# Rebuilding the prologue and moving value transposes, low halves and ring steps in a two-layer decoder kernel

### What does this kernel compute?

```python
def self_decoder_layer(x, mem, ...):
    proj = rmsnorm(x, norm_attn) @ w_in                       # 1024 x 2560
    q_sb, k_sb, v_sb, q_mem = jnp.split(proj, ...)
    o_sb = stick_breaking_attention(q_sb, k_sb, v_sb)         # 12 heads of 64
    o_mem = memory_branch(q_mem, mem, norm_mem, w_mem_kv)     # 4 heads, 256 memory tokens
    x = x + jnp.concatenate([o_sb, o_mem], axis=-1) @ w_out
    return x + conv_ffn(rmsnorm(x, norm_ffn), ffn_up, ffn_conv, ffn_down)

def cross_decoder_layer(x, k_sh, v_sh, mem, ...):
    proj = rmsnorm(x, norm_attn) @ w_in
    q_dil, q_mem = jnp.split(proj, [DIL_WIDTH], axis=-1)
    # three groups (window, dilation) of 4 heads over the shared k_sh, v_sh, combined by denominators
    o_mem = memory_branch(q_mem, mem, norm_mem, w_mem_kv)
    x = x + jnp.concatenate([o_dil, o_mem], axis=-1) @ w_out
    return x + conv_ffn(rmsnorm(x, norm_ffn), ffn_up, ffn_conv, ffn_down)

def memory_branch(q_mem, mem, norm_mem, w_mem_kv):
    k_m, v_m = jnp.split(rmsnorm(mem, norm_mem) @ w_mem_kv, 2, axis=-1)
    # full softmax over the memory tokens

def conv_ffn(x, w_up, w_conv, w_down):                        # 1024 -> 2 x 2816 -> 1024
    u = x @ w_up                                              # then a causal depthwise conv of width 3
    a, g = jnp.split(c, 2, axis=-1)
    return (jax.nn.silu(g) * a) @ w_down
```

### What does the change do?

The prologue loads the identity and negative ones first, then the memory in two row blocks, then weights; x comes in two column halves, the other constants after it, and the gains and conv tables are issued from ScalarE. The transposed memory gets a place of its own for each of its eight blocks, in four banks, instead of three banks in turn, its halves are made layer by layer (the first twelve ahead of the tiles, four between the first two), and the halves of x are made straight from the transposes in PSUM. The last memory value is transposed inside the first query tile. The value transposes of layer A come right behind the fill of their slot. In pass two of both output projections the low half of block x - 1 is made behind the addition of block x, ahead of the ring step. The ring step of the third tile of both FFNs and of the third layer-B tile comes ahead of the rms chain.

```diff
...
         m_nat = hT[:, 0:4, :].rearrange("p k t -> p (k t)").rearrange("p (t d) -> p t d", t=2)
-        m_junk = hT[:, 4:8, :].rearrange("p k t -> p (k t)").rearrange("p (t d) -> p t d", t=2)
+        m_junk = [sq[:].rearrange("p b t -> p (b t)"), hT[:, 4:6, :].rearrange("p k t -> p (k t)")]
+        TAB = banks[5]
+        MT = [(banks[2], banks[3], OB, TR)[k // 2][:, M * (k % 2):M * (k % 2) + M] for k in range(KT)]
+        YM = [0, 2, 1, 3, 4, 6, 5, 7] + [4, 6, 5, 7, 0, 2, 1, 3]
         qkf = af[:, 0:512]
...
         def _(sp):
-            sp.dma_start(cs[:], cst[:, CS_FROM:C_ALL]).then_inc(ld_cst, 16)
-            sp.dma_start(cst_nat, cst[:, 0:C_R]).then_inc(ld_cst, 16)
-            sp.dma_start(m_nat, mem[0].rearrange("(t p) d -> p t d", p=P)).then_inc(ld_mem, 16)
-            for i, g in enumerate((a_norm_attn[0], a_norm_mem[0], a_norm_ffn[0], kv_norm, b_norm_attn[0],
-                                   b_norm_mem[0], b_norm_ffn[0])):
-                sp.dma_start(gv[8 * i:8 * i + 8, :], g.rearrange("(k p) -> k p", p=P)).then_inc(ld_g, 16)
-            for dst, src in ((cw_nat, a_ffn_conv[0]), (cw2_nat, b_ffn_conv[0])):
-                sp.dma_start(dst[0:2 * FT, 0:3 * P].rearrange("f (t p) -> f t p", t=3),
-                             src.rearrange("t (f p) -> f t p", p=P)).then_inc(ld_cw, 16)
+            sp.dma_start(cs[:, 0:2 * P], cst[:, CS_FROM:CS_FROM + 2 * P]).then_inc(ld_id, 16)
+            for t in range(2):
+                sp.dma_start(m_nat[:, t, :], mem[0, P * t:P * (t + 1), :]).then_inc(ld_mem[t], 16)
...
                 if n == 2:
-                    sp.dma_start(x_nat, x[0].rearrange("(t p) d -> p t d", p=P)).then_inc(ld_x, 16)
+                    for hf in range(2):
+                        sp.dma_start(x_nat[:, :, half(hf)],
+                                     x[0, :, half(hf)].rearrange("(t p) d -> p t d", p=P)).then_inc(ld_x[hf], 16)
+                if n == 3:
+                    sp.dma_start(cst_nat, cst[:, 0:C_R]).then_inc(ld_cst, 16)
+                    sp.dma_start(cs[:, 2 * P:C_ALL - CS_FROM], cst[:, CS_FROM + 2 * P:C_ALL]).then_inc(ld_cst, 16)
                 load(n, n, tile_source(n))
...
+            def high_x(k):
+                act.wait_ge(x_tr, k + 1)
+                nc.scalar.activation(y_hi[:, k, :], banks[4 + k % 2][:], ACT.Copy, scale=gain(G_A, k)).then_inc(yhi, 1)
+            def square_x(k):
+                act.wait_ge(h_ready, k + 1)
+                if k >= 2:
+                    act.wait_ge(ss_add, k - 1)
+                nc.scalar.activation(sq[:, k % 2, :], hT[:, k, :], ACT.Square).then_inc(sq_done, 1)
             def rms(e):
...
+            for i, g in enumerate((a_norm_attn[0], a_norm_mem[0], a_norm_ffn[0], kv_norm, b_norm_attn[0],
+                                   b_norm_mem[0], b_norm_ffn[0])):
+                act.dma_start(gv[8 * i:8 * i + 8, :], g.rearrange("(k p) -> k p", p=P)).then_inc(ld_g, 16)
+            for dst, src in ((cw_nat, a_ffn_conv[0]), (cw2_nat, b_ffn_conv[0])):
+                act.dma_start(dst[0:2 * FT, 0:3 * P].rearrange("f (t p) -> f t p", t=3),
+                              src.rearrange("t (f p) -> f t p", p=P)).then_inc(ld_cw, 16)
             nc.scalar.preload_act_table_set("natural_log_exp_and_others")
-            act.wait_ge(ld_cst, 32)
-            nc.scalar.activation(cr[:], cst_nat, ACT.Copy).then_inc(cr_ready, 1)
-            act.wait_ge(ld_mem, 16)
-            act.wait_ge(cr_ready, 1)
             for t in range(2):
-                nc.scalar.activation(m_junk[:, t, :], m_nat[:, t, :], ACT.Square, accum_out=st[:, t:t + 1]).then_inc(m_sq, 1)
+                act.wait_ge(ld_mem[t], 16)
+                nc.scalar.activation(m_junk[t], m_nat[:, t, :], ACT.Square, accum_out=st[:, t:t + 1]).then_inc(m_sq, 1)
             act.wait_ge(m_var, 1)
...
             act.wait_ge(tab_tr, 1)
-            link(nc.scalar.activation(gains[:], TR[:, 0:56], ACT.Copy))
-            nc.scalar.activation(conv[:], TR[:, 64:64 + 264], ACT.Copy).then_inc(tab_ready, 1)
+            link(nc.scalar.activation(gains[:], TAB[:, 0:56], ACT.Copy))
+            nc.scalar.activation(conv[:], TAB[:, 64:64 + 264], ACT.Copy).then_inc(tab_ready, 1)
+            def mem_high(i):
+                l, k = i // KT, YM[i]
+                act.wait_ge(m_tr, k // 2 + 1)
+                same_bank = [j for j in range(i) if YM[j] // 2 == k // 2]
+                if same_bank:
+                    act.wait_ge(ym_lo, same_bank[-1] + 1)
+                nc.scalar.activation(ym[:, l, 0, k, :], MT[k], ACT.Copy, scale=gain((G_MA, G_MB)[l], k)).then_inc(ym_hi, 1)
             ring(0)
-            ring(1)
-            for k in range(KT):
-                act.wait_ge(m_tr, k + 1)
-                for l, g in ((0, G_MA), (1, G_MB)):
-                    nc.scalar.activation(ym[:, l, 0, k, :], YM_BANK[k % 3][:, 0:M], ACT.Copy,
-                                         scale=gain(g, k)).then_inc(ym_hi, 1)
+            for i in range(12):
+                mem_high(i)
+                if i == 3:
+                    ring(1)
...
                 l, f = divmod(n, 4)
+                if n:
+                    high_x(n)
                 ring(n + 2)
...
                     mem_v_high(mem_value(n - 1))
-                absorb(0, n)
+                if n == 0:
+                    high_x(0)
+                square_x(n)
+                if n < 2:
+                    mem_high(2 * n + 12)
+                    mem_high(2 * n + 13)
+                if n == 3:
+                    act.wait_ge(ld_cst, 32)
+                    nc.scalar.activation(cr[:], cst_nat, ACT.Copy).then_inc(cr_ready, 1)
...
+            mem_v_high(3)
             ring(N_QMA + 2)
-            mem_v_high(3)
             rms(0)
...
                     nc.scalar.activation(wf[:, u % 2, 0:n], ZB[u % 5][:, 0:n], ACT.Exp).then_inc(w_exp, 1)
-                for j in v_due(ATT_FILL, t - 1) if t else ():
+                fill_events(ATT_FILL[t])
+                for j in v_due(ATT_FILL, t):
                     pair_v_high(j)
-                fill_events(ATT_FILL[t])
                 for q, k in OUT_SLOT.get(t, ()):
...
-                    ring(n + 2, m + 2, turn)
+                    if not (isinstance(n, int) and n == n_up):
+                        ring(n + 2, m + 2, turn)
                     act.wait_ge(evicted, n + 1 - 22 * l)
...
                 t2 = (3 * l + 2) * 2 * FT
+                ring(n_up + 2)
                 rms(2 * l + 1)
...
+            ring(N_QMB + 2)
             rms(2)
             for f in range(2):
-                ring(N_QMB + f + 2)
+                if f:
+                    ring(N_QMB + f + 2)
                 qk_high(14 + f, qmB[:, 0, f, :], 1)
...
             dve.wait_ge(tab_ready, 1)
+            def mem_low(i):
+                l, k = i // KT, YM[i]
+                dve.wait_ge(ym_hi, i + 1)
+                nc.vector.scalar_tensor_tensor(out=ym[:, l, 1, k, :], in0=MT[k], scalar=gain((G_MA, G_MB)[l], k),
+                                               in1=ym[:, l, 0, k, :].bitcast(F32), op0=ALU.mult,
+                                               op1=ALU.subtract).then_inc(ym_lo, 1)
             ring(0)
-            for k in range(KT):
-                for l, g in ((0, G_MA), (1, G_MB)):
-                    dve.wait_ge(ym_hi, 2 * k + l + 1)
-                    if l == 0:
-                        dve.wait_ge(ym_hi, 2 * k + 2)
-                    nc.vector.scalar_tensor_tensor(out=ym[:, l, 1, k, :], in0=YM_BANK[k % 3][:, 0:M],
-                                                   scalar=gain(g, k), in1=ym[:, l, 0, k, :].bitcast(F32),
-                                                   op0=ALU.mult, op1=ALU.subtract).then_inc(ym_lo, 1)
-                if k == 1:
+            for i in range(12):
+                mem_low(i)
+                if i == 5:
                     ring(1)
...
             def x_tile(n):
-                dve.wait_ge(x_tr, n + 1)
+                dve.wait_ge(yhi, n + 1)
+                nc.vector.scalar_tensor_tensor(out=y_lo[:, n, :], in0=banks[4 + n % 2][:], scalar=gain(G_A, n),
+                                               in1=y_hi[:, n, :].bitcast(F32), op0=ALU.mult,
+                                               op1=ALU.subtract).then_inc(ylo, 1)
+                if n == 6:
+                    dve.wait_ge(cr_ready, 1)
                 nc.vector.tensor_copy(hT[:, n, :], banks[4 + n % 2][:]).then_inc(h_ready, 1)
...
                 if n == 0:
-                    dve.wait_ge(m_tr, KT)
                     x_tile(0)
-                absorb_low(0, n)
+                if n < 2:
+                    mem_low(2 * n + 12)
+                    mem_low(2 * n + 13)
...
+            mem_v_low(3)
             ring(N_QMA + 2)
-            mem_v_low(3)
             rms(0)
...
                     nc.vector.engine_nop().then_inc(evicted, 1)
+                if u and x:
+                    absorb_low(1, x - 1)
+                if x % 2:
```

(59 more changed lines are left out.)

### What did one profiled run look like?

The page is one execution under the profiler, slowest core; times in us unless marked ns, Lnnn a source line. Parts: engine busy times, 40 slices in busy tenths (PEclk is TensorE's granted clock), DMA queues, the critical chain, the costliest instruction groups (busy, mean ns, idle before and its releaser), DMA issues.

```text
span 1257.6 us, 16992 instructions
## 1 busy us (share of the span) xinstructions
PE 1213.7 (97%) x5975; PEld 997.6 (79%) x5975; DVE 809.1 (64%) x1251; ACT 556.0 (44%) x918; POOL 100.9 (8%) x133
## 2 busy tenths in 40 slices
PE   4899999999999999999999999999999999999998
PEld 3777887787788888878887878778788888878886
DVE  4866666667777777752247776877777777774226
ACT  5545665554444444441235553534544444442222
POOL 0300333333000000000002000001100000000000
PEclk9999999999999999999999999999999999999999
DMA  7421211212333333322250122122233333333552
GB/s 228 127 67 51 65 52 36 67 49 69 89 96 100 100 100 91 94 99 101 89 162 27 58 67 83 53 68 67 84 101 100 100 93 91 100 112 96 130 142 72
DMA packets 175701, 112.51 MB, mean 89 GB/s; under 512 B 20062, under 2 KB 167838, under 8 KB 175646
## 3 DMA queue, kind: packets, MB, share of 16 engines
q1 hardware_dynamic: 175646, 111.79, 29.9%
HBM read 107.58 MB, written 2.10 MB: 87 GB/s over the span
## 4 chain that ended last, share of the span: by engine, by line
PE 78%; DVE 10%; issue 5%; ACT 4%; POOL 2%; DMA 1%; DVEq 0%; SPq 0%; POOLq 0%; ACTq 0%
PE bank L1361 16%; PE bank L1362 16%; PE bank L1363 16%; PE bank L1648 8%; PE bank L1675 8%; DVE w_lo L893 2%; PE bank L1661 2%; DVE y_lo L899 2%; PE bank L1688 2%; ACT w_hi L584 1%; PE bank L1455 1%; POOL ar L564 1%; PE bank L1476 1%; PE bank L1788 1%; POOL ar L542 1%
## 5 line engine op out<-in xcount | busy, mean ns | idle before, releaser
L1361 PE MATMUL bank<-y_hi,w_hi 128*128 128x512 f32 x928 | 366.8, 395 | 8.4 <-DVEq L1033 3.9
L1363 PE MATMUL bank<-y_hi,w_lo 128*128 128x512 f32 x928 | 361.9, 390 | 0.0
L1362 PE MATMUL bank<-y_lo,w_hi 128*128 128x512 f32 x928 | 361.7, 390 | 0.0
L893 DVE TENSOR_TENSOR w_lo<-raw,w_hi 128x1024 fp32r<-128x1024 f32 x188 | 232.3, 1235 | 157.7 <-ACT w_hi L584 154.2
L584 ACT ACTIVATE w_hi<-raw 128x1024 fp32r<-128x1024 f32 x186 | 196.3, 1055 | 278.4 <-PE bank L1363 133.6
L1361 PEld LDWEIGHTS bank<-y_hi,w_hi 128*128 128x128 f32 x928 | 174.5, 188 | 49.4 <-issue 9.7
L1363 PEld LDWEIGHTS bank<-y_hi,w_lo 128*128 128x128 f32 x928 | 174.4, 188 | 36.8
L1362 PEld LDWEIGHTS bank<-y_lo,w_hi 128*128 128x128 f32 x928 | 174.6, 188 | 36.1 <-issue 1.2
L1648 PE MATMUL bank<-ar,w_hi 128*128 (+1 forms) x288 | 88.8, 389 | 0.8 <-DVE af L1125 0.8
L753 ACT ACTIVATE af<-af,conv 128x512 f32<-128x512 f32 x88 | 63.0, 716 | 35.8 <-DVE af L1125 35.8
L1675 PE MATMUL bank<-w_hi,ar 128*128 128x512 f32 x288 | 77.1, 389 | 0.8 <-DVE af L1125 0.8
(11 more groups left out here) (200 smaller groups left out, 1619.2 us busy)
## 6 DMA issues: line engine op xcount, KB each, us to landing
raw<-in_a_ffn_up SPq DMA_DIRECT2D x44, 512.0 KB, 3.8
raw<-in_b_ffn_up SPq DMA_DIRECT2D x44, 512.0 KB, 3.8
raw<-in_a_ffn_down SPq DMA_DIRECT2D x22, 512.0 KB, 3.2
raw<-in_b_ffn_down SPq DMA_DIRECT2D x22, 512.0 KB, 3.7
raw<-in_a_w_in SPq DMA_DIRECT2D x20, 512.0 KB, 3.8
raw<-in_w_kv_shared SPq DMA_DIRECT2D x12, 512.0 KB, 3.8
raw<-in_a_w_out SPq DMA_DIRECT2D x8, 512.0 KB, 3.5
raw<-in_b_w_in SPq DMA_DIRECT2D x8, 512.0 KB, 3.8
```

What stands on the lines that cost most here:

```text
L893: nc.vector.tensor_tensor(w_lo[:, m % SPLIT, :], raw[:, m % RAW, :], w_hi[:, m % SPLIT, :].bitcast(F32), ALU.subtract).then_inc(lo_done, 1)
L1361: mm(bank, w[0], y[0][:, k, :], start=(k == 0), stop=False)
L1362: mm(bank, w[0], y[1][:, k, :], start=False, stop=False)
L1363: last = mm(bank, w[1], y[0][:, k, :], start=False, stop=(k == KT - 1))
```

### What were the times without the change?

| | before |
|---|---|
| median of 3 runs | 1259.08 us (1258.56 to 1260.86) |
| the profiled execution | 1259.37 us, span 1257.6 us |
| PE busy | 1213.7 us, 97% |
| DVE busy | 809.1 us, 64% |
| ACT busy | 556.0 us, 44% |
| POOL busy | 100.9 us, 8% |
| DMA | 112.51 MB, mean 89 GB/s |

### Faster or slower?

Faster: a run takes 1.4% less time than it did.

The changed kernel takes 1241.60 us (median of 4 runs, 1241.32 to 1241.92) against 1258.82 us (median of 4 runs) for the kernel before on the same chip, 17.2 us less by the medians; the recorded ratio of the runs is 0.9858, with a 95% interval of 0.9846 to 0.9869. The span of the profiled execution is 1239.7 us.

A forecast was written before the change was run, and what follows sets the result against it. The prediction took TensorE, busy for 97% of the span, to bound the kernel. Its terms 3.5 + 3.5 + 3.5 + 2.7 + 3 + 2 = 18.2 us, less 1.5, gave 1242.4 us, range 1235 to 1250.

The forecast's parts named there:

- The prologue: Start of the kernel, before layer A's attention: four terms of 3.5, 3.5, 3.5 and 2.7 us.
- Earlier start: Prologue start: memory rows behind 128 KB instead of 960 KB, tables from another queue, about 3.5 us sooner.
- Halves without ping-pong: Prologue, before the first tile: sixteen memory halves no longer share three banks, a quarter deferred, 3.5 us.
- Tiles paced by VectorE: Prologue, eight tiles near 4 us: PSUM halves save some 0.8 us each, capped by TensorE's 3.4 us; 3.5 us.
- Last memory value: Prologue: the wait of 2.7 us for the last memory value goes.
- The value transposes of layer A ahead of the attention work of their slot: Layer A's attention: three waits, 3.9 us in all, for the bank a value transpose held should go, say 3 us.
- The ring steps ahead of the rms chain: Behind the rms chain: three waits for w_lo, 3.9 us in all, become smaller, about 2 us.
- The low halves made one block later in the output projections: Pass two of both output projections: the lagged low halves give under 0.5 us, not in the sum.
- The 1.5 us taken off for stalls that move: Whole kernel: 1.5 us deducted from the sum because the order on in-order engines gets tighter.

### Why the prediction came out right in time and wrong in its terms

The time was forecast as 1242.4 us and measured as 1241.60, but two large errors cancelled. The main cause of the 17.2 us (1258.82 to 1241.60) is that TensorE, which bounds the kernel, waits less for VectorE: from 75 us on its listed waits (0.2 us and more) fell from 15.7 to 7.3 us, and the prologue, where it waits for halves and for the last memory value, ends 7.7 us sooner. The gain is a sum of four nearly independent parts, each measured by putting it back alone: the old prologue costs 7.1 us (1248.73), the old place of layer A's value transposes 4.2 (1245.79), the ring steps (the halves of the next weight tile) behind the rms chain 3.2 (1244.76), and the low halves of both output projections without their lag 2.8 (1244.36). Each is good to about 1 us, as the changed kernel was not run side by side with them. That the errors cancelled to 0.8 us is luck.

- **The prologue, forecast as 3.5 + 3.5 + 3.5 + 2.7 = 13.2 us, gave 7.1.** This is the step that failed.
  - *Earlier start, 3.5.* The memory rows are loaded first. The forecast followed the memory load on the chain and took the tables for free. The memory does come sooner (first memory transpose at 12.1 instead of 15.3 us), but ScalarE and VectorE start on the halves when the gains are there, and the tables landed at 11.2 us instead of 12.0, a difference that is smaller than the spread between executions (10.3 to 12.0 us with the old loads). ScalarE stood idle for 3.0 us until the transposed tables were there. With only the loads put back in the old order the kernel took 1242.33 us, 0.7 more, which is within the error of 1 us. A chain shows one of two paths that are close, and the shorter one becomes the limit.
  - *Halves without ping-pong, 3.5.* Each memory block has its own place, so that its transposes no longer wait until an earlier block's halves are made, and a quarter of the halves is deferred. TensorE finished its transposes of the memory at 15.7 instead of 22.8 us, but that was TensorE running ahead. The lead measured on VectorE was 4.6 us behind the first memory tile, where the two terms together had 7.0, and 2.9 one tile later: the sixteen low halves are in VectorE's queue in any order. Making all sixteen ahead of the tiles took 1242.67 us, 1.1 more, so the deferral itself was a gain. The own places were not taken back alone; some 2 us of the 7.1 are left for them.
  - *Tiles paced by VectorE, 3.5.* The halves of x are made straight from PSUM. The forecast took the pace of the eight memory tiles from VectorE, close to 4 us each, against 3.4 us of work on TensorE. The saving on VectorE was right: the eight low halves fell from 1544 to 746 ns each, 6.4 us in all. The pace was not: in the old kernel TensorE went through the second to the eighth of these tiles in 25.0 us, 3.6 each, and waited only 1.7 us in all; in the new one they took 26.4 us with 2.3 us of waits. So VectorE had fallen behind without stopping TensorE all the way, and only what reached the end of the tiles and the query tile counted. With the halves of x made from SBUF again the kernel took 1243.31 us, 1.7 more, or 2.3 when the start of the loads is left out. The 3.5 does not come out of its own figures either, as 8 times 0.6 is 4.8.
  - *Last memory value, 2.7.* Its transposes moved into the first query tile, so that the sum of squares behind that tile no longer waits for it. With the transposes behind the tile again the kernel took 1244.41 us, 2.8 more. The size is right, the account was not complete, and that the size fits is partly luck: TensorE's granted clock was also lower behind the wait (0.66 between 56 and 61 us, half speed from 58 to 60), which the forecast left out. The first query tile without the transpose in it ended 1.4 us sooner, which offsets about as much, and 1.0 us of the wait stayed in the new kernel. The Trainium skill, page TensorE: Matmul & The Clock Gate, section "Part 1: The HAM clock gate (the "warmup" mystery)", has the throttled state as the default that activity releases; the trace agrees, with 0.66 behind a wait of 2.7 us and 1.00 in the same stretch without the wait.
- **The value transposes of layer A ahead of the attention work of their slot, forecast as 3 us, gave 4.2.** The row read was the right one, and it gave what was forecast: TensorE's three waits for the held bank were 3.9 us in all, and one of 1.0 us is left, so 2.9 went. The rest are smaller waits that the forecast left out; with the old place 0.7 us of them came back (0.4 behind TensorE's own sequencer, 0.3 on ScalarE).
- **The ring steps ahead of the rms chain, forecast as 2 us, gave 3.2.** The mechanism was right and the size too small. Three TensorE waits of 3.9 us in all for the low half of a weight tile went from the list. The forecast counted half of them. The ring step placed first could have delayed the chain by its own 1.2 us; at the first FFN it delayed it by 0.14 us, because it stands in time in which VectorE had waited for ScalarE (3.4 us with the step behind the chain).
- **The low halves made one block later in the output projections, forecast as under 0.5 us, gave 2.8.** The forecast looked at TensorE's small waits (0.4 and 0.5 us per projection) and not at what the order does to VectorE. Without the lag six weight halves took 1.5 us and 6 of the 16 low halves 1.8, because GpSimd's addition of squares ran at the same time; with the lag every weight half of these passes took 1.2 us and 2 of the 16 low halves 1.8, the others 0.75 to 1.17. The lag also fills time in which VectorE had waited for high halves, 1.7 us in 12. How the 2.8 us divide between the two was not tested. The Trainium skill, page SBUF — State Buffer, section "Who interferes with whom", says that a VectorE instruction with two SBUF inputs contends with a GpSimd instruction that reads SBUF, and that one with at most one SBUF input outside the two-port modes does not. The trace agrees with both: 1.78 against 0.75 us for the SBUF form, and 746 ns for the form that reads one operand from PSUM, six of whose eight in the prologue ran beside such an addition.
- **The 1.5 us taken off for stalls that move** rested on no row. It happened to bring the sum closer, which is luck.

Together the prologue was over-sized by 6.1 us, the three later parts were under-sized by 5.0 or so (10.2 against 5 to 5.5), and the deduction covered most of the rest.

### What carries over to other kernels?

Count a gain on the engine whose queue holds the work: where a change lets TensorE start 7 us sooner but leaves VectorE the same operations, the gain is VectorE's lead (here 4.6, then 2.9 us), and two terms for the same VectorE time must not be added. Before pricing an earlier load, find the second load that the next step needs (here the tables, which landed at 10.5 to 11.2 us in the new order and at 10.3 and 12.0 in the old one). A VectorE operation with two SBUF operands that started just behind a GpSimd addition took up to twice as long and more (1.78 against 0.75 us); reading one operand from PSUM took that back, and moving it by one slot did so for most of them. A list of TensorE's waits doesn't show this. Count a span from a milestone behind the first loads when two profiles are compared: their landing alone moved it by 0.7 us.

### What did the runs show of the hardware that was not expected?

- The cost of the contention depends on how the two operations meet. A low half of 128x512 that started 0.15 us behind the addition took 1.78 us and alone 0.75; a weight half of 128x1024 that met the last 0.4 us of one, and the start of the next, took 1.51 instead of 1.22. Where VectorE's operation had started first it kept its time and the addition took longer: with the low half at 283.58 us in the kernel without the lag (0.75 us) the addition that started at 283.75 took 1.74 us, against 1.29 to 1.34 for others.
- Small table loads gained almost nothing from a queue of their own while large loads ran on the other: the last of nine was issued from ScalarE at 4.5 us and landed 6.6 us later, at 11.1.

```profile
4.47 6.59 DMA ss<-in_b_ffn_conv
11.06 0.14 issue
11.20 0.32 PE bank L1439
```

(From the chain of the kernel after.) Issued from SyncE behind the memory rows the last one landed at 11.5 us. What holds them, their own 512-byte rows or the weights beside them, was not tried.
- A single TensorE wait of 2.7 or 3.0 us was followed by a stretch of half clock in all three runs that had one behind the start (the old prologue, the last memory value, all halves ahead), as in the kernel before; the kernel after, whose longest single TensorE wait behind the start is 1.4 us, shows no such stretch before TensorE's work ends.
- In the kernels before and after the granted clock reads 1.00 from the start of the trace, also while the first matmuls are slow: one 128x256 matmul started every 0.21 us until 24.7 us in the kernel before (17.7 us in the kernel after) and every 0.12 us from there. With all memory halves made ahead of the tiles the same matmuls stood 0.21 us apart from 28.7 to 30.4 us, where the granted clock read 0.50 between 28 and 30. So the clock of the first stretch is read from the spacing of the matmuls, not from that column.
